# Moving rows of a float32r kernel laid at one offset from 128 bytes, weight slots on multiples of 128

**Profile.** How to read it: one execution, slowest core, us unless ns; L and a number is a source line. 1 busy time by engine, 2 the same in 40 slices (tenths; PEclk the granted TensorE clock), 3 DMA queues, 4 the chain that set the end, 5 groups by cost and what they waited for, 6 DMA issues and landing times.

```text
span 514.4 us, 10555 instructions; the slowest of 8 cores (511.1 to 514.4 us)
## 1 busy us (share of the span) xinstructions
PE 504.1 (98%) x3832; PEld 486.5 (95%) x3832; DVE 299.3 (58%) x498; ACT 234.6 (46%) x379; POOL 49.1 (10%) x46
## 2 busy tenths in 40 slices
PE   6999999999999999999999999999999999999995
PEld 6999999999998888889999999999999999999994
DVE  2655543454798764351347666876678454658652
ACT  4455574344553323253443555445454446335452
POOL 1250000200045132000000000000010000000031
PEclk9999999999999999999999999999999999999998
DMA  7897564354563243223237444554466455574442
GB/s 211 283 297 284 204 207 164 122 165 143 204 189 124 83 140 106 82 88 117 86 101 253 137 164 139 189 166 141 148 177 212 150 196 173 192 256 165 166 124 83
DMA packets 24694, 85.28 MB, mean 166 GB/s; under 512 B 3388, under 2 KB 4036, under 8 KB 24388
## 3 DMA queue, kind: packets, MB, share of 16 engines
q1 hardware_dynamic: 22196, 76.22, 45.2%
q10 hardware_dynamic: 2304, 7.87, 4.5%
q0 software_dynamic: 144, 0.52, 0.4%
HBM read 82.47 MB, written 2.13 MB: 164 GB/s over the span
## 4 chain that ended last, share of the span: by engine, by line
PE 96%; DMA 1%; DVE 0%; issue 0%; ACT 0%; SPq 0%; DVEq 0%; POOL 0%; ACTq 0%; POOLq 0%
PE bank L1000 58%; PE bank L963 16%; PE bank L988 15%; PE bank L1012 2%; DMA k_prefix<-first_parts 1%; PE bank L1102 1%; PE bank L1103 1%; PE bank L1101 1%; PE bank L1043 0%; PE bank L1083 0%; PE bank L1107 0%; PE bank L1147 0%; PE bank L1118 0%; PE bank L1021 0%; PE bank L1086 0%
## 5 line engine op out<-in xcount | busy, mean ns | idle before, releaser
L598 DVE TENSOR_TENSOR operand_lo<-operand_raw,operand_hi 128x1024 fp32r<-128x1024 f32 x115 | 141.8, 1234 | 107.3 <-ACT operand_hi L397 102.7
L1000 PE MATMUL bank<-xn_hi,operand_hi 128*128 128x258 f32 (+1 forms) x640 | 183.7, 287 | 0.0
L1000 PE MATMUL bank<-xn_hi,operand_lo 128*128 128x258 f32 (+1 forms) x640 | 180.9, 283 | 0.0
L1000 PE MATMUL bank<-xn_lo,operand_hi 128*128 128x258 f32 (+1 forms) x640 | 180.1, 281 | 0.0
L397 ACT ACTIVATE operand_hi<-operand_raw 128x1024 fp32r<-128x1024 f32 x115 | 121.0, 1053 | 39.0 <-PE bank L1000 25.4
L1000 PEld LDWEIGHTS bank<-xn_hi,operand_hi 128*128 128x128 f32 x640 | 120.5, 188 | 0.7 <-issue 0.2
L1000 PEld LDWEIGHTS bank<-xn_lo,operand_hi 128*128 128x128 f32 x640 | 120.6, 188 | 0.3
L1000 PEld LDWEIGHTS bank<-xn_hi,operand_lo 128*128 128x128 f32 x640 | 120.2, 188 | 0.0
L963 PE MATMUL bank<-wk_hi,operand_hi 128*128 128x260 f32 x224 | 64.3, 287 | 2.6 <-DVE operand_lo L905 2.6
L963 PE MATMUL bank<-wk_hi,operand_lo 128*128 128x260 f32 x224 | 63.9, 285 | 0.0
L963 PE MATMUL bank<-wk_lo,operand_hi 128*128 128x260 f32 x224 | 63.9, 285 | 0.0
(11 more groups left out here) (253 smaller groups left out, 576.5 us busy)
## 6 DMA issues: line engine op xcount, KB each, us to landing
operand_raw<-blocks SPq DMA_DIRECT2D x104, 512.0 KB, 3.8
token_rows<-tiles_r ACTq DMA_DIRECT2D x14, 512.0 KB, 5.3
operand_raw<-tiles_r SPq DMA_DIRECT2D x14, 512.0 KB, 3.6
operand_raw<-tiles_t SPq DMA_DIRECT2D x11, 512.0 KB, 6.8
q_and_k<-x_own SPq DMA_DIRECT2D x2, 1040.0 KB, 10.7
k_prefix<-first_parts SPq DMA_DIRECT2D x4, 260.0 KB, 7.6
k_prefix<-first_parts SPq DMA_DIRECT2D x2, 520.0 KB, 9.7
operand_raw<-first_parts SPq DMA_DIRECT2D x4, 192.0 KB, 7.6
```

What stands on the lines that cost most here:

```text
L598: ins = nc.vector.tensor_tensor(WL[:, j % NHL], operand(j), high, ALU.subtract)
L1000: last = nc.tensor.matmul(row_of(b, n), w[:, s, k, :], x[:, k, c0:c0 + n], start=(k == 0 and m == 0), stop=(k == KB - 1 and m == 2))
```

**Starting point.**

| | value |
|---|---|
| median of 3 runs | 515.52 us (513.62 to 516.21) |
| the profiled execution: its own time, span of the slowest core | 515.97 us, 514.4 us |
| spans of the eight cores | 511.1 to 514.4 us, granted clock 0.992 to 0.997 |
| PE / PE weight loads / DVE / ACT / POOL busy | 98% / 95% / 58% / 46% / 10% |
| matmuls of line 1000 (258 and 260 columns) | 3 x (640 + 192) = 2496 |
| matmuls of line 963 (260 columns) | 3 x 224 = 672 |
| matmuls of line 988 (512 columns) | 3 x 112 = 336 |
| matmuls of line 1012 (256 columns) | 3 x 32 = 96 |
| granted clock in 30 to 250 us, 260 to 290 us and 320 to 500 us | 1.00 |

**Reference program.**

```python
xn = rmsnorm(x, norm_w)
proj = xn @ w_in                                  # 1024 -> 10248 columns
q, k, v, i_pre, f_pre, o_pre, z_m, b_g, c_g, x_c, z_c, g_m, g_c = split(proj)
h, C1, n1, m1 = mlstm_chunkwise(q, k * DQK ** -0.5, v, ig, lf, C0, n0, m0)   # 4 heads, 128 x 256 memory
h = headnorm(h) * sigmoid(o_pre) * silu(z_m)
y_m = h @ w_proj_m
y_c = (silu(z_c) * b_g * short_conv(c_g * x_c, conv0, conv_w)) @ w_proj_c
out = x + (sigmoid(g_m) * y_m + sigmoid(g_c) * y_c) @ w_out
y = rmsnorm(out, final_norm_w)
```

**Patch.** The first phase's and the later phases' tiles that TensorE reads as moving rows get a row pitch of 288 words (1152 bytes), and the row begins 16 words (64 bytes) behind a multiple of 128 bytes. `WKH` and `WKL` keep their two halves as two rows. `KWH` and `KWL` start 64 bytes in and keep their pitch of 2048 bytes. The rows of 260 columns in `XNH` and `XNL` begin two words ahead of those 64 bytes. A pad of 8 words (`to_line`) precedes `WKH`. To make room, `ACC`, `KWT`, `RX`, `VX` and `NW` move into the memory of the first phase, and the load of `CD`, which lies over it, is issued 8 jobs later and behind `n_mm`. Numbers of matmuls, their shapes and their order stay.

```diff
--- before.py
+++ after.py
@@ -54,6 +54,10 @@
 SAMPLE = OWN
 KIF = NH * DQK + 2 * NH
 KH = KIF // 2
+LINE = 32
+HALF_LINE = LINE // 2
+ROW = 288
+assert ROW % LINE == 0 and HALF_LINE + KH <= ROW and HALF_LINE + NC <= ROW and HALO <= HALF_LINE
 
 COL = dict(q=0, k=512, v=1024, i=2048, o=2056, z=3080, b=4104, c=5128, x=6152, s=7176, gm=8200, gc=9224)
 
@@ -81,6 +85,7 @@
 DECODE_AT = {S0 + d: stage for stage, d in enumerate((0, 3, 6, 8, 10))}
 H0 = S0 + 11
 WARM_UP = 16
+TO_LINE = 8
 LAST_PIECES = (0, P), (P, NC)
 FIRST_TILES = 3
 
@@ -146,15 +151,13 @@
             return ctx.enter_context(nc.sbuf_tensor(name, shape, dt))
 
 
-        XNH, XNL = sb("xn_hi", [P, KB, NX], F32R), sb("xn_lo", [P, KB, NX], F32R)
+        XNH, XNL = (sb(n, [P, KB, ROW], F32R)[:, :, HALF_LINE - HALO:HALF_LINE - HALO + NX] for n in ("xn_hi", "xn_lo"))
         RAW = sb("operand_raw", [P, NR, D])
         XF = RAW[:, 0:FIRST_TILES, :].rearrange("p t n -> p (t n)").rearrange("p (k t n) -> p k t n", k=KB, t=FIRST_TILES)
         WH, WL = sb("operand_hi", [P, NHL, KB, P], F32R), sb("operand_lo", [P, NHL, KB, P], F32R)
         QK = sb("q_and_k", [P, KB, NX])
         QT, KT = QK[:, 0:NH, 0:NC], QK[:, NH:2 * NH, 0:NC]
         Dm, QW = sb("decay", [P, NOWN, NH, P]), sb("q_weighted", [P, NOWN, NH, P])
-        ACC = sb("k_weighted_sum", [P, NH * DQK])
-        KWT = sb("k_weighted_tile", [P, 2, NH * DQK])
         SM = sb("small", [P, NSMALL])
         ident, mask, cumU, ones = (sb(n, [P, P]) for n in ("ident", "mask", "cum_upper", "ones"))
         HALF = sb("minus_half", [P, NPRE])
@@ -163,7 +166,6 @@
         GW = sb("gate_w", [P, KB, 4 * NH], F32R)
         ssx = sb("sumsq_tokens", [P, NPRE])
         rst = sb("rstd_tokens", [P, NPRE])
-        RX, VX, NW = (sb(n, [P, NX]) for n in ("rstd_own", "mean_square_own", "newton"))
         f_log, f_abs, a_in = (sb(n, [P, HT]) for n in ("f_log", "f_abs", "a_in"))
         b_cum, exp_negm, w_end, f_end, m_prev, suf, coef = (
             sb(n, [P, HC]) for n in ("b_cum", "exp_negm", "w_end", "f_end", "m_prev", "suffix", "k_coef"))
@@ -186,22 +188,27 @@
         JUNK = sb("junk", [P, DHV])
 
 
-        WKH, WKL = sb("wk_hi", [P, KB, KIF], F32R, first), sb("wk_lo", [P, KB, KIF], F32R, first)
+        sb("to_line", [P, TO_LINE])
+        WKH, WKL = (sb(n, [P, KB, 2, ROW], F32R, first)[:, :, :, HALF_LINE:HALF_LINE + KH] for n in ("wk_hi", "wk_lo"))
         KR = sb("k_prefix", [P, NPRE, NH * DQK], F32, first)
         ROWS = sb("token_rows", [P, 2, D], F32, first)
-        KWH, KWL = sb("kw_hi", [P, 3, NH * DQK], F32R, first), sb("kw_lo", [P, 3, NH * DQK], F32R, first)
+        KWH, KWL = (sb(n, [P, LINE + 3 * NH * DQK], F32R, first)[:, HALF_LINE:HALF_LINE + 3 * NH * DQK].rearrange("p (a n) -> p a n", a=3)
+                    for n in ("kw_hi", "kw_lo"))
         SQX = sb("x_squares", [P, KB, NX], F32, first)
+        RX, VX, NW = (sb(n, [P, NX], F32, first) for n in ("rstd_own", "mean_square_own", "newton"))
+        ACC = sb("k_weighted_sum", [P, NH * DQK], F32, first)
+        KWT = sb("k_weighted_tile", [P, 2, NH * DQK], F32, first)
         kr_flat = KR[:, :, :].rearrange("p t n -> p (t n)")
         WKR = kr_flat[:, NPRE * NH * DQK - KB * KIF:].rearrange("p (k n) -> p k n", k=KB)
         first.close()
 
 
         GA, CV, TM, TC = (sb(n, [P, KB, NC]) for n in ("gate", "conv", "gate_m", "gate_c"))
-        over = sb("over_wk_end", [P, 2 * KB * KIF - 4 * KB * NC])
-        ZH, ZL = sb("z_hi", [P, 2 * KB * NC], F32R), sb("z_lo", [P, 2 * KB * NC], F32R)
-        zh, zl = (z[:, 0:KB * NH * DQK].rearrange("p (m n) -> p m n", m=KB) for z in (ZH, ZL))
-        CVH, CVL = (z[:, 0:KB * NC].rearrange("p (k n) -> p k n", k=KB) for z in (ZH, ZL))
-        HGH, HGL = (z[:, KB * NC:].rearrange("p (k n) -> p k n", k=KB) for z in (ZH, ZL))
+        over = sb("over_wk_end", [P, 4 * KB * ROW - 4 * KB * NC])
+        ZH, ZL = sb("z_hi", [P, 2 * KB * ROW], F32R), sb("z_lo", [P, 2 * KB * ROW], F32R)
+        zh, zl = (z[:, HALF_LINE:HALF_LINE + KB * NH * DQK].rearrange("p (m n) -> p m n", m=KB) for z in (ZH, ZL))
+        CVH, CVL = (z[:, 0:KB * ROW].rearrange("p (k n) -> p k n", k=KB)[:, :, HALF_LINE:HALF_LINE + NC] for z in (ZH, ZL))
+        HGH, HGL = (z[:, KB * ROW:].rearrange("p (k n) -> p k n", k=KB)[:, :, HALF_LINE:HALF_LINE + NC] for z in (ZH, ZL))
         VT = sb("vT", [P, KB, NC])
         VA = sb("v_ones", [P, NOWN, NH, DHV + 1])
         CS = sb("C_state", [P, NH, DHV + 1])
@@ -294,8 +301,8 @@
                 load(FIRST_TILES)
                 sp.dma_start(QK[:, :, :], x_own).then_inc(xo_in, 16)
                 for j in range(4, NJ):
-                    if j == V0:
-                        sp.wait_ge(used, C0)
+                    if j == V0 + 8:
+                        sp.wait_ge(n_mm, 1)
                         sp.dma_start(CD[:, :, :], state_c).then_inc(cd_in, 16)
                     if j == OUT0 - 4:
                         sp.wait_ge(dec_mm, 2)
@@ -397,7 +404,7 @@
                     nc.scalar.activation(WH[:, j % NHL], operand(j), ACT.Copy, scale=scale).then_inc(hi_set, 1)
 
                 def wk_high(k):
-                    nc.scalar.activation(WKH[:, k, :], WKR[:, k, :], ACT.Copy, scale=small("norm", k)).then_inc(wk_hi, 1)
+                    nc.scalar.activation(WKH[:, k], WKR[:, k, :].rearrange("p (a n) -> p a n", a=2), ACT.Copy, scale=small("norm", k)).then_inc(wk_hi, 1)
 
                 def load_rows(i):
                     if i >= 2:
@@ -600,7 +607,7 @@
 
                 def wk_low(k):
                     dve.wait_ge(wk_hi, k + 1)
-                    nc.vector.scalar_tensor_tensor(out=WKL[:, k, :], in0=WKR[:, k, :], scalar=small("norm", k), in1=WKH[:, k, :].bitcast(F32),
+                    nc.vector.scalar_tensor_tensor(out=WKL[:, k], in0=WKR[:, k, :].rearrange("p (a n) -> p a n", a=2), scalar=small("norm", k), in1=WKH[:, k].bitcast(F32),
                                                    op0=ALU.mult, op1=ALU.subtract).then_inc(wk_lo, 1)
 
                 def key_weigh(i):
@@ -957,10 +964,10 @@
                 def keys(j, k):
 
                     s = j % NHL
-                    halves = (BK[BANKS[j][0][0]][:, 0:KH], 0, KH), (BK[BANKS[j][1][0]][:, 0:KH], KH, KIF)
-                    for dst, c0, c1 in halves:
+                    for half in range(2):
+                        dst = BK[BANKS[j][half][0]][:, 0:KH]
                         for m, (x, w) in enumerate(((WH, WKH), (WH, WKL), (WL, WKH))):
-                            last = nc.tensor.matmul(dst, x[:, s, k, :], w[:, k, c0:c1], start=(k == 0 and m == 0), stop=(k == KB - 1 and m == 2))
+                            last = nc.tensor.matmul(dst, x[:, s, k, :], w[:, k, half], start=(k == 0 and m == 0), stop=(k == KB - 1 and m == 2))
                     return last
 
                 def first_tiles():
```

**Predicted.** The prediction took TensorE to bound the kernel through the distance between matmul starts. 515.5 - 7.3 = 508.2 us, put at 509 us with some gain missing on rows that already lie well; range 502 to 517 us.

**After the run.** About level: a run takes 0.41% more time than it did.

The changed kernel takes 516.32 us (median of 18 runs, 515.87 to 518.53) beside 514.29 us for the kernel before (median of 18 runs): ratio 1.0041, 95% interval 1.0032 to 1.0051. It is 2.0 us slower, where 509 us was forecast.

A forecast was written before the change was run, and what follows sets the result against it.

The forecast's parts named there:

- TensorE bounds the kernel: Whole kernel: the chain of waits lies on TensorE for 96% of the span, so the distance between matmul starts counts.
- The moved tiles and the later load: VectorE and a transfer: the moved tiles and later load of the sample's state are not waited for; no time added.
- the distance depends on where a row begins: TensorE's matmul stream: the change can alter only the start-to-start distance; well-placed rows may cost 2 to 3 ns less.
- rows near 64 bytes are the cheap ones: Matmuls of 258 columns: three on rows at 56 and 72 bytes take 116.7 ns each, beside 120.0 and 121.1.
- the term of 3168 matmuls times 2.3 ns: Lines 1000 and 963, 2496 + 672 matmuls: 2.3 ns less for each, 7.3 us less in all.
- the fold: Sixteen matmuls of 256 columns, moving pieces on multiples of 128: 116.3 ns each, taken as support for well-placed rows costing less.
- nothing changes in the 336 matmuls of 512 columns: Matmuls of 512 columns: their pitch stays, so nothing was added to the forecast for them.
- weights and moving rows meeting at one fixed phase: All matmuls, rival: weights and moving rows meet in SBUF at one phase, 2 ns more each, 522 us; slower had 0.09.

**Why the prediction was wrong.**

**The main cause.** The kernel became 2.0 us slower because the matmuls that read the rows of the normalised input, in their new layout, start a little further apart. With those two tiles alone laid out as before and all else changed, the kernel took 514.68 us, a ratio of 1.0000 (0.999 to 1.001) to the kernel before. The 378 matmuls of 260 columns, whose rows begin 56 bytes behind a multiple of 128, went from 119.80 to 122.10 ns from start to start (+0.87 us), and 1530 of 258 columns, which begin at 64 bytes, from 119.73 to 120.27 ns (+0.83 us). With the rows moved 8 bytes on, to 64 and 72 bytes, the same matmuls took 118.91 and 119.38 ns and the kernel 514.02 us, 0.9987 of before (0.9977 to 0.9997).

**That TensorE bounds the kernel, and that only the distance between two starts counts: right.** The differences of the distances, times their counts, add up to +1.98 us, beside a measured 2.0 us. The moved tiles and the later load cost nothing that can be seen: with only the input rows put back, the time is that of before.

**That the distance depends on where a row begins: right, but the sign was not to be had from the evidence.** Series of 96 matmuls with all other engines idle gave 117.8 to 123.3 ns for 260 columns at fifteen offsets, in no order that the offset alone would give.

**That rows near 64 bytes are the cheap ones, as three matmuls on the rows k = 3 and k = 4 of the eight (56 and 72 bytes behind a multiple of 128) took 0.35 us where the others took 0.36: this is the step that failed.** Half of that dip was rounding: at a resolution of 1 ns the three took 355 ns, 118.3 each, beside 120.0 and 120.3 in the nine ahead of and behind them. The rest is real, but no run ties it to the offset of these two rows. In the steady stretches the distances follow a fixed cycle, the same on every core to 1 or 2 ns. Here are 24 of them, in ns, each from one start to the next, of one such job of 258 columns before (k = 0 first, three for each k) and of one after:

```
before 117 114 121 123 118 119 122 117 123 122 114 118 120 117 116 118 120 119 127 117 123 120 122 119  mean 119.4
after  119 122 118 121 116 119 123 121 118 118 125 119 122 122 119 117 127 116 121 119 121 119 119 125  mean 120.25
```

The 118, 120, 117 in the middle of the upper row (the twelfth to the fourteenth) are those three. But a short distance in such a cycle is followed or preceded by a long one, and the lower row, where every matmul reads a row at 64 bytes and a weight slot at 0, still swings from 116 to 127 ns. How long one matmul takes within a cycle says nothing of what a stream takes in which all are placed like it. At the changed rows the stream of 258 columns took 120.3 ns, 0.5 more instead of 2.3 less, and at the 56 bytes that the 260 columns got, 122.1. With TensorE alone and all eight rows at 56, 64 or 72 bytes, 258 columns took 120.6, 120.3 and 119.1 ns; only the last is below the 119.45 ns of the rows before. So the term of 3168 matmuls times 2.3 ns had the wrong sign: a gain of 7.3 us was forecast, and the same groups lost 1.3 us (keys -0.60, input rows +0.83 and +0.87, last products +0.16).

**That the fold (four times 24 matmuls of 256 columns, whose moving pieces come from the weight slots) takes 116.3 ns because its pieces are aligned: wrong.** Its pieces stayed on multiples of 128, and it went from 115.15 to 117.78 ns. With the same addresses to the byte it took 114.31 ns when only the input rows were put back, and 113.32 ns when only the weighted keys in the stage ahead of it were moved. So its alignment does not set its distance; what the stream was doing before it counts.

**That nothing changes in the 336 matmuls of 512 columns, as their pitch and offset stay: wrong by 0.47 us.** The low rows had come to lie 6272 bytes behind the high ones and not 6144. Put back to 6144, the 512 columns took 228.95 ns beside 230.30.

**That weights and moving rows meeting at one fixed phase would make it slower (522 us at 2 ns a matmul): the direction came, the reason did not.** With the input rows 8 bytes further on, still all at one offset, the kernel took 514.02 us, and the keys, now all at one offset, became cheaper (119.70 to 118.80 ns). That 516.3 us lies inside the range of 502 to 517 us is luck: the range reached past no change at all.

**What was ruled out.** Other engines or transfers: TensorE alone, at the addresses of before and of after, shows 119.45 and 120.34 ns for 258 columns, 119.66 and 122.8 for 260. The distance of tiles from the weight slots: the kernel before with 2560 bytes more between them took 514.58 us (ratio 0.9998, 0.9978 to 1.0019) and kept all its distances to 0.1 ns; 128 to 1792 bytes more to the weights moved a series of TensorE alone by 0.13 ns at most. The number of 64-byte pieces that a row touches: 260 columns at 60 bytes touch 18 and took 118.4 ns, at 72 bytes 17 and took 122.2 ns.

**What stays open.** By which rule the offsets of moving rows, of weights (64 bytes more on the weights: 120.34 to 120.89 ns) and the state of the stream make one cycle or another was not found. The mean of a series of TensorE alone agrees on all eight cores to 0.02 ns, and one set of addresses can have two such means.

**What to carry to other kernels.**

Where float32r matmuls run back to back, as here, a last percent of TensorE can lie in the start of the moving rows, but it has to be measured as a whole stream at the very addresses and column counts of the kernel; a kernel of TensorE alone told the values of the real one to 0.3 ns for the products and keys of 258 and 260 columns, with 0.7 ns too much for the row at 56 bytes. It missed the fold (113.3 ns for 115.2 and 117.8), and for 512 columns as before it gave 233.3 in one turn and the kernel's 228.9 in the other: what runs ahead of a series has to be that of the kernel too. When one tile is read at two starts (here 258 columns from the third word and 260 from the first), both starts need a good place: the common layout was chosen for one, and the other paid 2.3 ns a matmul. Don't read the worth of a layout from a dip of one or two matmuls within a repeating cycle, nor from two spans of single executions, which here were both 514.4 us.

**What the runs showed of the hardware.**

- At a granted clock of 1.00 a stream of one pair of float32r operands takes 117.8, 173.3 and 228.9 ns at 256, 384 and 512 columns: 55.6 ns for 128 columns more, 0.434 ns each. Those are with the row at 64 bytes; at 0 bytes 512 columns took 226.7 ns. At 128 columns it is 111.6 ns and not 62, so there something else than the columns holds it; no run shows what. The Trainium skill, "TensorE: Matmul & The Clock Gate", section "Back-to-back issue gap", gives N / 2.4 + 2.5 ns as the gap of a single matmul, an estimate by it of 215.8 ns at 512 columns and 109.2 at 256, and about 81 and 131 ns for 128 and 512 columns in a sustained stream with weight loads. This float32r stream, with a weight load for each matmul, does not agree (111.6 and 228.9 ns), and the measurement decides.
- The sequence of distances is a fixed cycle with swings of some 10 ns (114 to 127 ns in a job of 258 columns before), the same on all eight cores to 1 or 2 ns.
- The same addresses can run in two steady cycles, by what ran before: 118.68 and 122.20 ns (one pair, 258 columns), 228.85 and 233.33 ns (512 columns), 113.3 and 117.8 ns (the fold).
